# The first FFN's gate: tanh on ScalarE with an added VectorE step, in place of SiLU

**Profiler page.** How to read it: one execution, slowest core, us unless ns; L and a number is a source line. 1 busy time by engine, 2 the same in 40 slices (tenths; PEclk the granted TensorE clock), 3 DMA queues, 4 the chain that set the end, 5 groups by cost and what they waited for, 6 DMA issues and landing times.

```text
span 3194.2 us, 46483 instructions; the slowest of 8 cores (3156.8 to 3194.2 us)
## 1 busy us (share of the span) xinstructions
PE 2837.5 (89%) x12760; PEld 1279.7 (40%) x12760; DVE 1532.0 (48%) x2265; ACT 1832.9 (57%) x2996; POOL 275.7 (9%) x399
## 2 busy tenths in 40 slices
PE   3877999999999999955688999999999999999997
PEld 1333434343434343422233434444444444444443
DVE  3313565646555555477236653544535425424542
ACT  1223575757575756564555637467377487588321
POOL 1000202020211112121200000000000000000000
PEclk8998999999999999977898999999999999999998
DMA  9997565757575757532433463543723623522664
GB/s 189 218 211 191 158 200 156 206 155 204 157 205 150 204 153 185 153 101 91 112 118 129 138 218 97 177 150 114 230 75 125 195 79 120 168 73 102 195 212 145
DMA packets 180147, 499.68 MB, mean 156 GB/s; under 512 B 23160, under 2 KB 23672, under 8 KB 178936
## 3 DMA queue, kind: packets, MB, share of 16 engines
q1 hardware_dynamic: 158160, 412.73, 41.0%
q0 software_dynamic: 21744, 83.97, 12.7%
HBM read 450.02 MB, written 108.27 MB: 175 GB/s over the span
## 4 chain that ended last, share of the span: by engine, by line
PE 60%; DVE 12%; ACT 9%; DMA 9%; issue 7%; POOL 1%; SPq 1%; DVEq 0%; ACTq 0%; POOLq 0%
PE ps L976 20%; PE ps L991 17%; PE ps L947 7%; PE ps L956 7%; PE ps L1001 5%; PE ps L1054 3%; DMA AR<-gu1b 2%; DVE AR L1456 2%; DVE AR L1596 1%; ACT L1294 1%; PE ps L932 1%; DMA AR<-dn 1%; DVE AR L1459 1%; ACT AR L1294 1%; ACT L1115 1%
## 5 line engine op out<-in xcount | busy, mean ns | idle before, releaser
L976 PE MATMUL ps<-AR 128*128 128x512 bf16 x5632 | 1376.2, 387 | 154.9 <-ACT AR L1294 46.0
L976 PEld LDWEIGHTS ps<-AR 128*128 128x128 bf16 x5632 | 553.3, 99 | 843.8 <-issue 248.2
L991 PE MATMUL ps<-AR 128*128 128x512 bf16 x2816 | 725.7, 381 | 14.1 <-DMA AR<-dn 8.6
L1164 ACT ACTIVATE AR<-ps 128x512 bf16<-128x512 f32 (+3 forms) x1152 | 623.5, 566 | 194.0 <-PE ps L947 153.9
L947 PE MATMUL ps<-AR 96*128 96x512 bf16 (+4 forms) x1152 | 424.2, 368 | 66.4 <-ACT AR L1164 55.7
L956 PE MATMUL ps<-AR 128*96 128x512 bf16 (+3 forms) x1152 | 424.1, 369 | 3.9 <-DVE AR L1599 3.8
L991 PEld LDWEIGHTS ps<-AR 128*128 128x128 bf16 x2816 | 274.4, 98 | 330.5 <-issue 28.9
L1623 DVE TENSOR_TENSOR AR<-AR,ps 128x512 bf16<-128x512 f32 x176 | 120.6, 686 | 420.9 <-PE ps L976 218.2
L1660 DVE SCALAR_TENSOR_TENSOR AR<-AR,ps 128x512 f32<-128x512 f32 x176 | 120.7, 686 | 412.0 <-ACT AR L1351 411.0
L1596 DVE RECIPROCAL AR<-ps 32x512 f32<-32x512 f32 x52 | 174.4, 3354 | 239.5 <-PE ps L956 238.7
L1294 ACT ACTIVATE AR<-ps 128x512 f32<-128x512 f32 x176 | 104.7, 596 | 263.4 <-PE ps L976 262.5
(11 more groups left out here) (132 smaller groups left out, 2223.6 us busy)
## 6 DMA issues: line engine op xcount, KB each, us to landing
AR<-gu2b SPq DMA_DIRECT2D x176, 512.0 KB, 3.8
AR<-gu1b SPq DMA_DIRECT2D x154, 512.0 KB, 5.4
AR<-dn2b SPq DMA_DIRECT2D x128, 352.0 KB, 3.1
AR<-dn1b SPq DMA_DIRECT2D x112, 352.0 KB, 3.2
h<-AR SPq DMA_DIRECT2D x128, 256.0 KB, 3.4
AR<-h SPq DMA_DIRECT2D x128, 256.0 KB, 4.2
AR<-xT SPq DMA_DIRECT2D x120, 256.0 KB, 6.0
AR<-woutb SPq DMA_DIRECT2D x32, 512.0 KB, 4.5
```

The lines of the kernel that those rows point to most:

```text
L976: ins = e.matmul(ps, lhsT=Wv[:, o:o + 128], rhs=XN[kc], start=kc == 0, stop=kc == 7)
L991: ins = e.matmul(ps, lhsT=Wv[:, o:o + 128], rhs=HID[j], start=j == 0, stop=j == 21)
L1164: e.activation(out=pt(a, t)[:, qlo:T], in_=ps[:, qlo:T], func=AF.Exp, scale=SCALE).then_inc(s_p, 1)
```

**Starting point.**

| | before |
|---|---|
| device time, median of 3 runs | 3189.48 us (3184.22 to 3393.27) |
| profiled execution | 3195.69 us, span 3194.2 us |
| TensorE busy | 2837.5 us, 89% |
| ScalarE busy | 1832.9 us, 57% |
| VectorE busy | 1532.0 us, 48% |
| first FFN after its first tile, 200 to 1400 us | a little over a third of the span |

**Computes.**

```python
# D_MODEL 1024, BATCH 8, SEQ 4096, D_FF 2816, float32 in and out
def swiglu(x, w_gate, w_up, w_down):
    return (jax.nn.silu(x @ w_gate) * (x @ w_up)) @ w_down

f = swiglu(rms_norm(h, g_ffn1_pre), w_ffn1_gate, w_ffn1_up, w_ffn1_down)   # first FFN
h = h + 0.5 * rms_norm(f, g_ffn1_post)
m = hybrid_mixer(rms_norm(h, g_mix_pre), ...)     # RG-LRU heads beside latent attention
h = h + rms_norm(m, g_mix_post)
f = swiglu(rms_norm(h, g_ffn2_pre), w_ffn2_gate, w_ffn2_up, w_ffn2_down)   # second FFN
return h + 0.5 * rms_norm(f, g_ffn2_post)
```

**Patch.** In the first FFN ScalarE computes tanh(g/2) in place of SiLU(g). VectorE first makes (tanh + 1)·g from the buffer and the PSUM bank, then half of that times u. The bank of g is now free after VectorE's first step and no longer after ScalarE's.

```diff
             if kind == "g":
-                return [(s_si, 22 * i + c + 1)] if i < NT else [(s_sg, 22 * (i - NT) + c + 1)]
+                return [(s_sg, 22 * i + c + 1)]
...
-                            e.activation(out=SG[J % 2], in_=bank(("g", n, s)), func=AF.Silu).then_inc(s_si, 1)
+                            e.activation(out=SG[J % 2], in_=bank(("g", n, s)), func=AF.Tanh, scale=0.5).then_inc(s_si, 1)
...
                             e.wait_ge(s_si, J + 1)
-                            e.wait_ge(s_u, J + 1)
                             if s == 0 and n > 0:
                                 e.wait_ge(s_dn, 16 * n)
-                            e.tensor_tensor(out=HID[s], in0=SG[J % 2], in1=bank(("u", n, s)), op=ALU.mult).then_inc(s_hid, 1)
+                            e.scalar_tensor_tensor(out=SG[J % 2], in0=SG[J % 2], scalar=1.0, in1=bank(("g", n, s)), op0=ALU.add, op1=ALU.mult).then_inc(s_sg, 1)
+                            e.wait_ge(s_sg, J + 1)
+                            e.wait_ge(s_u, J + 1)
+                            e.scalar_tensor_tensor(out=HID[s], in0=SG[J % 2], scalar=0.5, in1=bank(("u", n, s)), op0=ALU.mult, op1=ALU.mult).then_inc(s_hid, 1)
```

More of the change, by code:

```diff
@@ L1660, in _ @@
                             e.scalar_tensor_tensor(out=SG[J % 2], in0=SG[J % 2], scalar=1.0, in1=bank(("g", n, s)), op0=ALU.add, op1=ALU.mult).then_inc(s_sg, 1)
-                            e.wait_ge(s_sg, J - 22 * NT + 1)
+                            e.wait_ge(s_sg, J + 1)
                             e.wait_ge(s_u, J + 1)
```

**Forecast.** The prediction took TensorE as the limit where the change acts. It summed 10 us lost to g's later bank release and 22 us returned, 10 - 22 = -12 us, so 3189 - 12 = 3177 us, range 3152 to 3200 us.

**After the run.** Change in run time: +1.2%.

The changed kernel took 3237.09 us (median of 6 executions, 3232.89 to 3629.45) against 3197.86 us for the kernel before in the same comparison: 1.0123 of it, 95% interval 1.0076 to 1.0169, or 39 us slower. The profiled execution spans 3233.5 us.

The account below looks back on a forecast made before the run.

Parts of the forecast that it names:

- the hold: First FFN: g's bank comes free only after VectorE's added step, behind its queue; 10 us, about half the second FFN's 22.3.
- the change takes table loads off ScalarE: First FFN's gate: before, 76 of 154 SiLUs load a table, GELU 20 times, exponential 18, at 1.28 us each; loads should fall.
- the return of the loads: TensorE in the first FFN: 22 us gained, out of 36 us that the gate costs on the path there.
- 106 us of VectorE's new work: One added step of about 0.69 us in 154 slots, mostly inside 371.7 us of VectorE idling before the multiply by u.
- its way to a slower kernel: Recurrence's long VectorE stretches hold g's bank: some 50 at 1 us, 50 us against at most 30 returned; near 3209 us.

**Why the prediction was wrong.**

Forecast were 3177 us, 12 us faster, in a range of 3152 to 3200 us. Measured were 3237.09 us, 1.0123 of the kernel before, 39 us slower. The direction was wrong.

**The main cause.** In the stages of the first FFN that also carry mixer work, VectorE has long stretches in its queue, and TensorE has only three banks for gate, up and down. The change gave VectorE a second step per slot and made that step free g's bank. Both cost, and are of like size. With the bank freed by ScalarE again and VectorE's work kept (the step leaves the factor g out), the kernel took 1.0044 of the time before; so the hold is worth 0.8%, about 25 us. With tanh on ScalarE and no second VectorE step it took 0.9958; so the step's work is worth 0.86%, about 27 us, even when it holds no bank of g. The saved table loads return 0.42%, 13 us. By the intervals of these ratios the three are good to some 16, 9 and 7 us, an estimate. The sum, 25 + 27 - 13 = 39 us, is the measured loss by the way it is split. The length of a stage, a separate measure, splits alike: 4.0 + 5.5 - 2.1 = 7.4 us, from 163.7 to 171.1 us.

**That the change takes table loads off ScalarE: right.** Measured are 62 fewer. The gate's fell from 76 to 39, the GELU's from 20 to 1, the exponential's only from 18 to 12. Which functions ran between two loads stands in ScalarE's timeline, here that of core 5 over the whole span. In the kernel before, tanh and the exponential ran together in 38 of these stretches, tanh and GELU in 11, the exponential and GELU in none, the logarithm and tanh in none; in the changed kernel in 56, 30, none and none. There the gate's 39 loads all followed a stretch of the logarithm and the exponential, and the exponential's 12 a stretch in which a GELU had run with the gate's tanh, as in these rows of the changed kernel (L1255 is the GELU, L1294 the gate's tanh, L1269 a tanh and L1271 the exponential of the recurrence):

```profile
735.88 0.62 ACT L1255 ACTIVATE AR<-ps 128x512 f32<-128x512 f32 x1
...
738.32 0.60 ACT L1294 ACTIVATE AR<-ps 128x512 f32<-128x512 f32 x1 [1.82 <-PE ps L976]
...
739.29 0.72 ACT L1269 ACTIVATE AR<-AR,CL 128x512 f32<-128x512 f32 x1
740.09 1.28 ACT L1271 ACT_TABLE_LOAD   x1
741.38 0.72 ACT L1271 ACTIVATE AR<-AR,CL 128x512 f32<-128x512 f32 x1
```

The 6 exponentials that lost their load stood in stretches without a GELU.

**The 22 us that the sum takes off as the return of the loads: no run shows them.** In their place tanh alone returned 13 us. TensorE's waits for ScalarE did fall, over four stages from 21.7 to 4.5 us on one core with tanh alone, but its waits for weights rose from 4.3 to 19.0 us there (on the other cores to between 3.5 and 16.5 us). A share of the return went to the transfers, which the forecast left out, though weights were TensorE's largest wait there before: 37.6 us between 200 and 1400 us.

**That 106 us of VectorE's new work would lie "mostly inside" the 371.7 us in which it idled ahead of the multiply, at no cost: the step that failed first.** The work cost about 27 us. The idle time was a sum over all slots, and the slots with long queues had little of it: where the recurrence and the residual stand in the same slots, VectorE of the changed kernel was busy 26.44 of 30.03 us (759.97 to 790.00 us). With the work kept and g's bank freed by ScalarE, the work cost 5.5 us a stage; with the residual additions shortened to 1 of 512 columns as well, 3.7 us; with the end of the recurrence shortened too, 1.9 us, and the waits for u's bank fell from 23.3 to 3.3 us over four stages. Up to 0.6 us of the 5.5 and the 3.7 is owed to those runs themselves, in which one added step of a stage took 1.22 us. The last 1.9 us are only partly explained.

**That the hold costs half of what the second FFN shows, 10 us: the second failure.** It cost about 25 us. In the second FFN TensorE's waits for the like step are 22.3 us in all; in the first they came to 62.8 us, where 35.6 us for ScalarE and the multiply by u had stood before. The queue decides: behind the eight steps that normalise the mixer's input, 5.38 us together, TensorE waited 3.48 us in five stages running, though ScalarE had read g some 2.4 us before TensorE went on. The forecast named the recurrence's stretches as its way to a slower kernel, at 3209 us. They did hold the bank: the next longest wait of a stage, 3.06 us, was behind the end of the recurrence and a residual addition. But the longest was behind another stretch, and the work's own cost was not in that sum.

**What the forecast did not have: the clock.** After one wait of 3.48 us the granted clock was 0.50, and 7 matmuls filled 2 us in place of 11. After the 2.00 us wait in the same place of the kernel before it had stayed at 1.00. Over four stages the mean fell from 0.99 to 0.97 and TensorE was busy 10.4 us longer for the same matmuls, beside 16.0 us of longer waits. What lowers it was not shown: after the wait of 3.48 us that ended at 301.87 us it had stayed at 1.00.

A fourth bank for gate, up and down took the changed kernel from 1.0123 to 1.0036, and the kernel before to 1.0015; with it the change costs 0.2% in place of 1.2%. That fits the cause: with the fourth bank the waits for the added step fell from 41.7 to 19.8 us over four stages.

**What to carry to other kernels.**

Idle time of an engine is worth something only in the slot where it lies (371.7 us of it did not keep the added work from costing some 27 us here): before adding a step to an in-order queue, read that queue slot by slot, and look at what stands ahead of the new step where the program is crowded. When the last reader of a PSUM bank moves from one engine to another, the bank's release can wait for that engine's long stretches, here so that TensorE waited 3.48 us behind one of 5.38 us; a spare bank took back 0.9 of the 1.2% lost, and a stretch cut in pieces might, which was not tried. And a long wait of TensorE can be paid twice, as the wait and in the matmuls behind it: after five of the six waits of 3.48 us for the added step the granted clock was 0.50.

**What was not expected of the hardware.**

Where VectorE's added step ran beside a step of GpSimd (POOL, L790, 32x512), its time was not the same in two kernels that differ in where its inputs lie. With both inputs in SBUF (the run in which ScalarE frees g's bank) it took 1.22 us; with one input in PSUM (the changed kernel) 0.69 us, at the same distance behind GpSimd's start. First the run with both in SBUF, then the changed kernel:

```profile
700.29 1.28 POOL L790 TENSOR_TENSOR AR<-AR 32x512 bf16<-32x512 f32 x1
700.90 1.22 DVE L1622 SCALAR_TENSOR_TENSOR AR<-AR 128x512 f32<-128x512 f32 x1 [3.83 <-ACT AR L1294]
...
723.87 1.28 POOL L790 TENSOR_TENSOR AR<-AR 32x512 bf16<-32x512 f32 x1
724.48 0.69 DVE L1622 SCALAR_TENSOR_TENSOR AR<-AR,ps 128x512 f32<-128x512 f32 x1 [3.83 <-ACT AR L1294]
```

This happened six times on each of the eight cores, once a stage, and always so. All other executions of the step took about 0.69 us in both kernels (medians 691 and 686 ns at 128x512 in float32), so an operand in PSUM was not the slower one here. Whether the place of the input decides, and why, was not tested.
